# Expert rows moved by indirect transfers, and expert weights split in halves, in a two-layer decoder trunk

### Which function is being tuned?

```python
for layer in range(2):
    x = x + hybrid_mixer(rms_norm(x, norm_mix[layer]), ...)
    x = x + memory_cross_attention(rms_norm(x, norm_x[layer]), ...)
    h = rms_norm(x, norm_ffn[layer])
    x = x + (swiglu(h, ...) if layer == 0 else moe_swiglu(h, ...))
return rms_norm(x, norm_final)

def swiglu(h, wg, wu, wd):
    return (silu(h @ wg) * (h @ wu)) @ wd

def moe_swiglu(h, w_router, wg, wu, wd):       # h 256 x 1024, 8 experts, 1024 -> 3584 -> 1024, all float32
    top_v, top_i = top_k(h @ w_router, 2)
    gate = softmax(top_v)
    comb = sum(one_hot(top_i, 8) * gate[..., None], axis=-2)
    out = 0
    for e in range(8):
        out = out + comb[..., e:e+1] * swiglu(h, wg[e], wu[e], wd[e])
    return out
```

### Which lines change?

From the second item on, the rows of an item come by an indirect transfer issued by GpSimd (`take`) from a copy of `x` in DRAM, and TensorE only transposes them (`turn_rows`); the result of an item is added to a second copy of `x` in DRAM by an accumulating indirect transfer (`put`) in the item after. The last item is still added by matmuls, onto `x` read back from DRAM. Row numbers, the row scale and the gate of every slot come from a small matmul (`info`). The first item is gathered from rows that are not yet normalised, and the row scale is applied in the SiLU and in the multiplication. Every expert weight block is rounded and subtracted in two halves, and TensorE may begin with the first half.

```diff
+            pool.wait_ge(x_half, 8)
+            pool.dma_start(x_rows.rearrange("(t p) d -> p t d", p=P), x[:]).then_inc(put_done, 16)
+            pool.dma_start(sums[0:SEQ, :].rearrange("(t p) d -> p t d", p=P), x[:]).then_inc(put_done, 16)
+
+            def take(it):
+                pool.drain()
+                pool.wait_ge(take_ready, it)
+                if isinstance(it, int):
+                    pool.wait_ge(put_done, 32)
+                    pool.wait_ge(xg_lo, NT)
+                    pool.wait_ge(gath_done, 2)
+                else:
+                    pool.wait_ge(gath_done, it * 2)
+                nc.gpsimd.tensor_tensor(pool_step[:], stat[:, 2:3], stat[:, 3:4], ALU.mult)
+                pool.indirect_dma_start(out=xg[:], out_offset=None, in_=x_rows, in_offset=bass.IndirectOffsetOnAxis(ap=take_next[:], axis=0)) \
+                    .then_inc(xg_in, 16)
+
+            def put(it):
+                pool.drain()
+                pool.wait_ge(md_hi, it)
+                pool.wait_ge(put_ready, it)
+                pool.wait_ge(put_done, it * 16 + 16)
+                nc.gpsimd.tensor_tensor(pool_step[:], stat[:, 2:3], stat[:, 3:4], ALU.mult)
+                pool.indirect_dma_start(out=sums, out_offset=bass.IndirectOffsetOnAxis(ap=put_now[:], axis=0), in_=down_rows[:], in_offset=None,
+                                        compute_op=ALU.add).then_inc(put_done, 16)
+
+            take(1)
             pool.wait_ge(items_ready, 1)
             pool.dma_start(gfin[:], gfin_d.partition_broadcast(P)).then_inc(gfin_in, 16)
+            n_items = pool.value_load(items_i[0:1, NCOL:NCOL + 1], min_val=E, max_val=2 * E)
+            with pool.Fori(1, n_items) as it:
+                put(it)
+                take(it + 1)
+            pool.drain()
+            pool.wait_ge(put_done, n_items * 16 + 16)
+            nc.gpsimd.tensor_tensor(pool_step[:], stat[:, 2:3], stat[:, 3:4], ALU.mult)
+            pool.dma_start(x[:], sums[0:SEQ, :].rearrange("(t p) d -> p t d", p=P)).then_inc(xg_in, 16)
...
+            def mhi_half(kind, n, part):
+                if part == 0:
+                    act.wait_ge(w_used[kind], n + MOE_USED[kind])
+                    act.wait_ge(w_in_ring[kind], (n + (MOE_FILLS[kind] + 1)) * 16)
+                half = slice(part * 2048, (part + 1) * 2048)
+                nc.scalar.activation(whi[kind][:, half], stage[kind][:, half], ACT.Copy).then_inc(w_hi[kind] if part else half_hi[kind], 1)
+
             def mhi(kind, n, first=False):
 
-                if not first:
-                    act.wait_ge(w_used[kind], n + MOE_USED[kind])
-                hi(kind, n + (MOE_FILLS[kind] + 1))
+                if first:
+                    hi(kind, n + (MOE_FILLS[kind] + 1))
+                else:
+                    mhi_half(kind, n, 0)
+                    mhi_half(kind, n, 1)
...
-                nc.scalar.activation(xs_hi[:, t, :], x[:, t, :], ACT.Copy, scale=stat[:, 6 + t:7 + t]).then_inc(xg_hi, 1)
+                act.wait_ge(x_half, 4 + 2 * t + 2)
+                nc.scalar.activation(xs_hi[:, t, :], x[:, t, :], ACT.Copy).then_inc(xg_hi, 1)
...
+            def rows_of(it):
+                act.wait_ge(put_ready, it)
+                act.wait_ge(put_done, it * 16 + 16)
+                nc.scalar.activation(down_rows[:].rearrange("p (b n) -> p b n", b=2), PS[:, 2:4, :], ACT.Copy, scale=gate_slot).then_inc(md_hi, 1)
...
-                    if not begin:
+                    if first and s == 1:
+                        mhi(1, 1)
+                        mhi_half(2, 0, 0)
+                    elif not begin:
                         mhi(1, n)
                     if s == 1 and not first:
                         act.wait_ge(w_used[2], it * MOE_STEPS + MOE_USED[2])
-                        down_parts()
-                    if not begin:
+                        rows_of(it)
...
+                    if s == 0:
+                        act.wait_ge(slot_ready, it + 1)
+                    nc.scalar.activation(hid_tok[:, 0, :], bank(0), ACT.Silu, scale=rstd_slot).then_inc(m_silu, 1)
...
-                    if s == 5:
-                        act.wait_ge(ohT_done, it + 1)
-                        nc.scalar.activation(gate_slot, bank(6)[:, SEQ:SEQ + 1], ACT.Copy)
-                        nc.scalar.activation(onehot_T[:], bank(6)[:, 0:SEQ], ACT.Copy).then_inc(ohT_ready, 1)
...
+            def first_gather():
+                pe.wait_ge(xg_hi, 2)
+                pe.wait_ge(xg_lo, 1)
+                pe.wait_ge(oh_ready, 1)
+                for b in range(2):
+                    for k in range(4 * b, 4 * b + 4):
+                        out, cols = bank(6 + b)[:, (k % 4) * P:(k % 4) * P + CAP], slice(k * P, (k + 1) * P)
+                        mm(out, xs_hi[:, 0, cols], onehot[:, 0, :], start=(k % 4 == 0), stop=False, skip_group_check=True)
+                        mm(out, xs_hi[:, 1, cols], onehot[:, 1, :], start=False, stop=False, skip_group_check=True)
+                        mm(out, xs_lo[:, 0, cols], onehot[:, 0, :], start=False, stop=False, skip_group_check=True)
+                    pe.wait_ge(xg_lo, 2)
+                    for k in range(4 * b, 4 * b + 4):
+                        out, cols = bank(6 + b)[:, (k % 4) * P:(k % 4) * P + CAP], slice(k * P, (k + 1) * P)
+                        ins = mm(out, xs_lo[:, 1, cols], onehot[:, 1, :], start=False, stop=True, skip_group_check=True)
+                    ins.then_inc(gath_done, 1)
...
+            def info(cols):
+                for t in range(NT):
+                    ins = mm(bank(5)[:, cols], f32(onehot[:, t, :]), info_tok[:, t, cols], start=(t == 0), stop=(t == NT - 1))
+                ins.then_inc(info_done, 1)
+
+            def turn_rows(it):
+                pe.wait_ge(xg_in, it * 16)
+                for k in range(KD):
+                    ins = nc.tensor.transpose(bank(6 + k // 4)[:, (k % 4) * P:(k % 4) * P + P], xg[:, k * P:(k + 1) * P], ident)
+                    if k % 4 == 3:
+                        ins.then_inc(gath_done, 1)
...
-                pe.wait_ge(w_lo[2], n + MOE_FILLS[2])
+                pe.wait_ge(half_lo[2], n)
                 pe.wait_ge(ma_lo, n)
...
+                        if hf == 0 and c == 2:
+                            pe.wait_ge(w_lo[2], n + MOE_FILLS[2])
                         ins = product(bank(2 + hf), a_hi[:, c * P:(c + 1) * P], a_lo[:, c * P:(c + 1) * P], wh[:, c, cols], wl[:, c, cols],
...
-            def scatter(it, j):
-
-                t, hf = divmod(j, 2)
-                if j == 0:
...
-                mm(bank(5), onehot_T[:, t * P:(t + 1) * P], down_hi[:, hf * 512:(hf + 1) * 512], start=True, stop=False)
-                mm(bank(5), onehot_T[:, t * P:(t + 1) * P], down_lo[:, hf * 512:(hf + 1) * 512], start=False, stop=True).then_inc(sc_done, 1)
...
                             pe.wait_ge(w_lo[2], MOE_FILLS[2])
+                        elif halves:
+                            pe.wait_ge(half_lo[kind], n - 1 + kind)
...
                                 pe.wait_ge(e_lo_s, it * 2 + (k // 4 + 1))
+                            if halves and k == 4:
+                                pe.wait_ge(w_lo[kind], n + (MOE_FILLS[kind] + 1))
                             ins = product(bank(kind), e_hi[:, k, :], e_lo[:, k, :], wh[:, k, :], wl[:, k, :], k == 0, k == KD - 1)
...
-                        pe.wait_ge(ohT_ready, it + 1)
-                        gather(it + 1)
+                        turn_rows(it + 1)
...
                         if s == 1 and not first:
-                            pe.wait_ge(md_lo, it)
+                            pe.wait_ge(md_hi, it)
                         down_e(n, s == 1, s == 0)
-                    if 1 <= s <= 4 and not first:
-                        scatter(it, s - 1)
-                    if s == 4:
-                        for t in range(NT):
-                            nc.tensor.transpose(bank(6)[:, t * P:(t + 1) * P], f32(onehot[:, t, :]), ident)
-                        pe.wait_ge(gt_ready, it + 1)
-                        for t in range(NT):
-                            ins = mm(bank(6)[:, SEQ:SEQ + 1], f32(onehot[:, t, :]), gate_tok[:, t:t + 1], start=(t == 0), stop=(t == NT - 1))
-                        ins.then_inc(ohT_done, 1)
-
...
+                    if first and s == 1:
+                        pe.wait_ge(gt_ready, 2)
+                        info(slice(3, 4))
+                    if s == 3:
+                        pe.wait_ge(oh_ready, it + 2)
+                        info(slice(0, 4))
+
+            first_gather()
...
+            n_row = [0]
...
+            def slots_of():
+                V.scalar_tensor_tensor(out=row_f[:], in0=info_next[:, 1:2], scalar=spare_neg, in1=info_next[:, 0:1], op0=ALU.mult, op1=ALU.add) \
+                    .then_inc(row_done, 1)
+
...
+            def mlo_half(kind, n, part, whole=False):
+                if part or whole:
+                    dve.wait_ge(w_hi[kind], n + (MOE_FILLS[kind] + 1))
```

(193 more changed lines are left out.)

13 lines of the change are left out of this document (2 added, 11 removed).

### Where does the old version spend its time?

One profiled execution on the slowest core, in us unless ns is written; L12 is line 12 of the kernel. 1 busy time (PEld: TensorE's weight loads), 2 busy tenths in 40 slices (PEclk: granted clock), 3 DMA queues, 4 the chain that ended last, 5 costly groups with the idle time before them and its releaser, 6 DMA issues.

```text
span 1715.1 us, 22102 instructions
## 1 busy us (share of the span) xinstructions
PE 1656.1 (97%) x8996; PEld 1403.5 (82%) x8996; DVE 1229.6 (72%) x885; ACT 1007.8 (59%) x840; POOL 18.0 (1%) x27
## 2 busy tenths in 40 slices
PE   7889999999988999899999999999999999999997
PEld 7769889999876987788878888888878888888876
DVE  5655554454564645788888888888878888888885
ACT  6544344434554434567766767667667667676663
POOL 0000000000000001000000000000000000000000
PEclk9999999999998999899999999999999999999999
DMA  8515325555441445699899999999998998999992
GB/s 312 197 50 189 131 98 207 180 187 209 162 197 50 151 151 191 228 355 368 334 350 347 354 358 354 354 362 332 362 348 332 355 362 344 366 354 344 347 350 103
DMA packets 36184, 459.78 MB, mean 268 GB/s; under 512 B 4129, under 2 KB 4385, under 8 KB 6433
## 3 DMA queue, kind: packets, MB, share of 16 engines
q1 hardware_dynamic: 35136, 455.00, 70.5%
q0 software_dynamic: 848, 3.48, 0.6%
q10 hardware_dynamic: 144, 0.52, 0.1%
HBM read 457.94 MB, written 1.05 MB: 268 GB/s over the span
## 4 chain that ended last, share of the span: by engine, by line
PE 52%; DMA 20%; DVE 14%; ACT 11%; issue 2%; SPq 0%; POOLq 0%; POOL 0%; ACTq 0%; DVEq 0%
DMA stage<-wm_dram 19%; PE PS L742 15%; PE PS L744 15%; PE PS L743 15%; DVE wlo L1270 11%; ACT whi L378 9%; DMA stage<-wl_dram 1%; PE PS L1035 1%; PE PS L1007 1%; ACT probs L417 1%; PE PS L748 1%; PE PS L806 1%; PE PS L1164 1%; PE PS L1163 1%; PE PS L825 1%
## 5 line engine op out<-in xcount | busy, mean ns | idle before, releaser
L1270 DVE TENSOR_TENSOR wlo<-stage,whi 128x4096 fp32r<-128x4096 f32 (+2 forms) x227 | 930.7, 4101 | 293.5 <-ACT whi L378 292.1
L378 ACT ACTIVATE whi<-stage 128x4096 fp32r<-128x4096 f32 (+2 forms) x228 | 768.7, 3373 | 381.9 <-DMA stage<-wm_dram 248.3
L742 PE MATMUL PS<-whi,e_hi 128*128 128x512 f32 x896 | 357.5, 399 | 6.1 <-DVE wlo L1270 3.5
L744 PE MATMUL PS<-whi,e_lo 128*128 128x512 f32 x896 | 351.7, 393 | 0.0
L743 PE MATMUL PS<-wlo,e_hi 128*128 128x512 f32 x896 | 351.2, 392 | 0.0
L742 PEld LDWEIGHTS PS<-whi,e_hi 128*128 128x128 f32 x896 | 169.6, 189 | 41.6 <-DVE wlo L1270 4.7
L744 PEld LDWEIGHTS PS<-whi,e_lo 128*128 128x128 f32 x896 | 169.4, 189 | 36.3
L743 PEld LDWEIGHTS PS<-wlo,e_hi 128*128 128x128 f32 x896 | 169.7, 189 | 33.3
L742 PE MATMUL PS<-whi,a_hi 128*128 128x512 f32 x448 | 176.7, 394 | 5.7 <-DVE a_lo L1779 5.5
L744 PE MATMUL PS<-whi,a_lo 128*128 128x512 f32 x448 | 174.7, 390 | 0.0
L743 PE MATMUL PS<-wlo,a_hi 128*128 128x512 f32 x448 | 174.7, 390 | 0.0
(11 more groups left out here) (302 smaller groups left out, 1842.0 us busy)
## 6 DMA issues: line engine op xcount, KB each, us to landing
stage<-wm_dram SPq DMA_DIRECT2D x168, 2048.0 KB, 9.6
stage<-wl_dram SPq DMA_DIRECT2D x20, 2048.0 KB, 8.0
stage<-wf_dram SPq DMA_DIRECT2D x33, 1024.0 KB, 4.8
stage<-wl_dram SPq DMA_DIRECT2D x7, 1816.0 KB, 8.9
w1k<-wl_dram SPq DMA_DIRECT2D x2, 2048.0 KB, 7.8
w1v<-wl_dram SPq DMA_DIRECT2D x2, 2048.0 KB, 12.2
xs<-mem_dram POOLq DMA_DIRECT2D x2, 1024.0 KB, 7.9
stage<-wl_dram SPq DMA_DIRECT2D x4, 454.0 KB, 7.6
```

Of the source, the lines that this page charges most:

```text
L378: nc.scalar.activation(whi[slot][:, 0:n], stage[slot][:, 0:n], ACT.Copy).then_inc(w_hi[slot], 1)
L742: mm(out, ah, bh, start=start, stop=False)
L744: return mm(out, al, bh, start=False, stop=stop)
L1270: V.tensor_tensor(wlo[slot][:, 0:n], stage[slot][:, 0:n], f32(whi[slot][:, 0:n]), ALU.subtract).then_inc(w_lo[slot], 1)
```

### How long did it take before?

| | us |
|---|---|
| median of 3 runs (lowest to highest) | 1710.59 (1707.67 to 1715.94) |
| the profiled execution, its own time | 1716.89 |
| its span in the profile | 1715.1 |
| PE busy | 1656.1 (97%) |
| DVE busy | 1229.6 (72%) |
| ACT busy | 1007.8 (59%) |
| POOL busy | 18.0 (1%) |
| queue 1 (weights): 455.00 MB, share of 16 DMA engines | 70.5% |

### What did the forecast say?

The prediction took TensorE (121.6 us an item after the change) and DMA (121.2) as nearly equal limits, with an item near 122.5 us. Start and end cancelling, 1710.6 - 24.5 gave 1686 us, range 1668 to 1708.

### Did it help?

Faster: a run takes 2.9% less time than it did.

The kernel after takes 1661.84 us (median of 4 runs, 1660.33 to 1667.38) against 1712.82 us for the kernel before in the same comparison: a ratio of 0.9711 with a 95% interval of 0.9676 to 0.9746. It is 51 us faster, about twice the 26.8 us that the forecast of 1686 us meant against that median, and under the lower end of the range, 1668.

What follows compares the result with a forecast made beforehand.

Steps and rivals of the forecast that it cites:

- Two limits, TensorE and DMA, almost on each other: Expert layer, one item of 126 us: TensorE busy for all of it, the sixteen DMA engines for 0.94, 118.4 us.
- halves overlap them by about 1.8 us: Weight slot: 3.64 us in ScalarE and 4.44 in VectorE overlap by about 1.8 us, so each load starts earlier.
- In one item of 126 us TensorE is busy for all of it: Expert layer: TensorE taken as busy for the whole 126 us item, the figure from which 4.4 us net was subtracted.
- What the transfers take from TensorE: Later items: 3.5, 1.8 and 0.6 us of matmuls and transposes go, 1.5 us comes in; net 4.4, leaving 121.6 us.
- 118.4 us of DMA time an item, and with 2.8 for the rows 121.2: DMA per item: about 1 MB of rows beside 44 MB adds 2.8 us, so DMA must be busy nearly always.
- An item near 122.5 us, 24.5 us over seven items: Later items: the two limits still disturb each other, so 3.5 us less an item, 24.5 us over seven.
- Start and end about cancel: First item starts without the norm, but two copies of x go to DRAM and x is read back; about zero.
- The way to a slower kernel, an accumulating transfer that lands too late for VectorE: VectorE's wait in an item's third step: 8 us lost per item against 3.5 gained, about 1742 us; slower given 0.18.

### Why was the prediction wrong?

**The main cause.** The kernel before was held by the loop of a weight slot: a load of 2 MB beside the loads of the other slots, 9.6 us (median), then 3.64 us of rounding on ScalarE and 4.44 us of subtracting on VectorE, and only then the next load. With the hand-overs that is about 17.9 us a step and 125 us an item of seven steps. The chain that ended last in the kernel before goes round a slot in this way (start, length):

```profile
1232.27 9.94 DMA stage<-wm_dram
1242.24 3.64 ACT whi L378
1245.90 4.43 DVE wlo L1270
...
1250.49 10.06 DMA stage<-wm_dram
```

TensorE's own work, 123.7 us an item, lay only 1.7 us below the measured 125.4, so the loop and TensorE were nearly equal limits. With the indirect transfers alone, the gather and scatter matmuls gone and the blocks whole, the kernel took 1720.09 us against 1710.66 before: nothing gained, 126.5 us an item. With the halves alone it took 1694.01: 123.7 us an item, which is TensorE's work with the matmul gather and scatter. With both, 1661.84: 119.1 us an item. So the halves opened the loop, and the transfers then lowered the limit behind it; neither part gives the 51 us, and the sum of the two alone would have been some 7 us. A further pair of runs moves the loop by itself: in the kernel after, but with TensorE waiting for whole blocks, the time is 1664.02 us (0.9717 of the kernel before) with the blocks cut in the middle and 1693.48 (0.9906) with the cut at three quarters, where the slot spends 7.5 us between two loads and not 6.6.

The kernel did come out faster, as forecast, but not for the reason that the forecast added up: the gain that it added up, the matmuls taken from TensorE, gave nothing by itself, and the halves, to which it gave no microseconds of their own, had to come first.

**Two limits, TensorE and DMA, almost on each other: the step that failed first.** There was a third, the loop, and it was the one that held. The prediction named its parts, 3.64 and 4.44 us, and that halves overlap them by about 1.8 us (the slot is now free 1.7 us earlier, 6.6 us after a load against 8.3), but used this only as help for the DMA engines and never added the round up to a step: 9.6 + 3.64 + 4.44 and 0.2 of hand-overs are 17.9 us, which over seven steps is 125.2 us, the item of the kernel before.

**"In one item of 126 us TensorE is busy for all of it" and so its work is 126 us: mis-sized.** The 126 was the length of the window; from one token transpose (the four transposes of `hid_tok` in each step) to the same one six items later, an item is 125.4 us. And the profile's busy share bridged the short waits, since a matmul's modelled length of 0.39 us is longer than the 0.23 us between two starts, as TensorE's timeline in the kernel before shows (start, length):

```profile
1639.68 0.39 PE L742 MATMUL PS<-whi,e_hi 128*128 128x512 f32 x1
1639.91 0.39 PE L743 MATMUL PS<-wlo,e_hi 128*128 128x512 f32 x1
```

With the halves alone, where no two matmuls start more than 0.32 us apart, the same matmuls need 123.7 us an item. The Trainium skill's page "Perfetto Trace Analysis", section "Identifying the Most-Contended Engine", says that matmul busy share is a poor measure of how near TensorE is to its limit, because matmuls are pipelined; the trace agrees, with 126.00 busy of 126.00 us where an item of 125.4 us holds 123.7 us of work.

**What the transfers take from TensorE: right.** Forecast 4.4 us net an item, measured 123.7 - 119.1 = 4.6; the transposes and the small matmuls that come in cost 0.79 and 0.36 us, estimated together at 1.5. In the kernel after TensorE is the limit: over six items no two of its matmuls start more than 0.54 us apart. That limit was therefore 119.1 us and not the forecast 121.6; 2.3 of the 2.5 us between them are the 126 that the forecast started from.

**118.4 us of DMA time an item, and with 2.8 for the rows 121.2: the floor was none.** The DMA engines carried the 44 MB of weights and 1 MB of rows in 119.0 us, at a share of 0.98 and 382 GB/s. A share of 0.94 at 352 GB/s was not the price of those bytes: the rate rose by 8.5% once the slots were free sooner. How far it can rise no run shows. The Trainium skill's page "Perfetto Trace Analysis", in the same section, warns that the occupancy of sixteen DMA engines misleads; here the shares 0.94 and 0.98 stood for 352 and 382 GB/s, 4% against 8.5%.

**An item near 122.5 us, 24.5 us over seven items: it was 119.1.** The kernel before stood at 125.4 and not 126, so an item gained 6.3 us where 3.5 was forecast, 37.6 us over the six measured and 6.5 in the last. **"Start and end about cancel": they did not.** In the profiled pair the first item is 8.0 us shorter, its steps of up to 21.0 us having become 16.8 to 17.7, and the stretch ahead of its first token transpose 4.9 us, of which 1.5 lies ahead of the change. The two things that the forecast set against each other at the start, a first item that does not wait for the norm and two copies of x to DRAM, do about cancel: from one matmul that all kernels have at about 647 us to the first token transpose it is 64.6 us before and 64.0 with the transfers alone, which bring both. With the halves alone it is 59.4 us and in the kernel after 61.2 (one execution each), so what the forecast left out is that the halves, with the order of work that came with them, shorten the start. The reading back of x at the end costs nothing that shows: from the last token transpose to the end it is 20.1 us before and after.

**The way to a slower kernel, an accumulating transfer that lands too late for VectorE, did not come about.** VectorE does wait, in an item's third step, for the accumulating transfer of that item. In the kernel after, that transfer took 13.0 to 15.4 us to land. GpSimd's timeline for one item, and then VectorE's at the copy that follows its wait (start, length):

```profile
943.51 1.59 POOL L401 DMA_INDIRECT sums<-down_rows,put_now  x1 [0.15 <-issue]
```

```profile
967.40 0.68 DVE L1907 TENSOR_TENSOR a_lo<-PS,a_hi 128x512 fp32r<-128x512 f32 x1
968.00 0.14 DVE L1944 COPY put_now<-put_next 128x1 int32<-128x1 int32 x1
```

Issued at 943.5, it has landed by about 959 us even at the longest of these times, some 9 us before VectorE comes to the wait, and VectorE goes straight on from its work.

Open: why the transfers alone are 0.4% slower than the kernel before. The items of that kernel are 1.2 us longer (126.5 against 125.4) and move 1 MB more beside the same loads; a weight block lands in 9.6 us there and in 9.4 before (means over these items), and over seven rounds of a slot that is about as much. That the added bytes make the loads longer is not shown, as a run without them was not made.

### What carries over to other kernels?

Where a buffer is single, add up its whole round, from load through every engine that must finish with it to the next load, and hold that against the work of each engine: a busy TensorE and busy DMA engines can both be filling a loop that neither of them sets. When two limits lie within a few per cent, the part of a change that relieves one of them alone shows little (here 17 us, or nothing), and both together show the rest; so price a change of two parts by the limit that is left after both, and not by adding the parts. Take an engine's work from the spacing of its instructions, not from its busy share.

### What did the runs show of the hardware?

Over six items of the kernel after (714.6 us) the DMA engines moved 379 GB/s at a share of 0.98:

```profile
809.60:1524.20 714.60, 714.43 (x3265) 591.56 (x3264) 636.86 (x446) 533.52 (x390) 43.25 (x24) 1.00 0.98 379
```

The Trainium skill's page "HBM Reference", section "Specifications (TRN2)", gives about 358 GB/s as a core's share of its memory when the neighbouring core streams too, and says that a core alone measures well above; with one core running, 379 agrees.

In the kernel after, an indirect transfer of 128 rows of 4 KB took 13.4 us to land as a gather and 14.7 us as an accumulating scatter, both beside weight loads of 2 MB that took 9.9 us each (medians). Issuing them kept GpSimd busy for 2.9 and 1.6 us in the kernel after, by the profile's rough account of that engine; in the other kernels with transfers it was 1.0 to 4.8 and 1.6 to 2.4 us. Cutting an operation of 4096 columns into two cost little: 2 x 1.91 us against 3.64 on ScalarE and 2 x 2.29 us against 4.42 on VectorE.
